# A norm's squares: the last one of each half added on VectorE, and the column sums taken from one operand

### What does this kernel compute?

```python
def _rmsnorm(x, g):
    y = xf * lax.rsqrt(jnp.mean(xf * xf, axis=-1, keepdims=True) + EPS)
    return y * g
...
for l in range(DEPTH):                       # DEPTH = 2, D_MODEL = 1024, SEQ = 512
    u = _modulate(_rmsnorm(x, norm_g[l, 0]), ada[:, 0], ada[:, 1])
    x = x + 0.5 * ada[:, 2][:, None, :] * _swiglu(u, w_ff1_up[l], w_ff1_down[l])
    u = _modulate(_rmsnorm(x, norm_g[l, 1]), ada[:, 3], ada[:, 4])
    x = x + ada[:, 5][:, None, :] * _token_mixing(u, w_in[l], ...)
    u = _modulate(_rmsnorm(x, norm_g[l, 2]), ada[:, 6], ada[:, 7])
    x = x + 0.5 * ada[:, 8][:, None, :] * _swiglu(u, w_ff2_up[l], w_ff2_down[l])
```

### Which lines change?

The square of the last tile of each half (m = 7) is now written beside that of m = 6, into the other half of `squares`, and VectorE adds it into `sq_sum` as well, so there are nine additions for each norm where there were seven. `norm_sum` then takes its columns from `sq_sum` alone, with half of the matmuls. The second half's sum moves from behind k step 1 to behind k step 2, and the semaphore counts follow.

```diff
--- before.py
+++ after.py
@@ -116,7 +116,7 @@
 FH = S // 2
 HX = KT + 2
 XS_SLOTS = 8
-SUM_K, SPREAD_K, SUM_B_K, SPREAD_B_K = 4, 4, 1, 5
+SUM_K, SPREAD_K, SUM_B_K, SPREAD_B_K = 4, 4, 2, 5
 U_STEPS = 2 * KT
 FIRST = AHEAD
 OUT_BANKS = 6
@@ -278,6 +278,10 @@
 
         def x_full(k):
             return xs[:, 2 * (k % 4):2 * (k % 4) + 2, :].rearrange("p a f -> p (a f)")
+
+        def square_at(step):
+
+            return slice(0, S) if step < KT - 2 else slice((step - KT) % 2 * FH, (step - KT) % 2 * FH + FH)
 
         def sem(name):
             return ctx.enter_context(nc.semaphore(name))
@@ -644,10 +648,10 @@
                 m, frames = ((step, slice(0, S)) if step < KT - 2
                              else (KT - 2 + (step - KT) % 2, slice(0, FH) if step < KT else slice(FH, S)))
                 act.wait_ge(x_updated, x_before(*divmod(e, 3)) - HX + step + 1)
-                added = {KT - 1: KT - 2, KT: KT - 3, KT + 1: KT - 1}.get(step, step - 1)
+                added = {KT - 1: KT - 3, KT: KT - 2, KT + 1: KT - 1}.get(step, step - 1)
                 if added > 0:
-                    act.wait_ge(squares_added, (KT - 1) * (e - 1) + added)
-                nc.scalar.activation((squares if m else sq_sum)[:, frames], x_t[:, m, frames], ACT.Square
+                    act.wait_ge(squares_added, (KT + 1) * (e - 1) + added)
+                nc.scalar.activation((squares if m else sq_sum)[:, square_at(step)], x_t[:, m, frames], ACT.Square
                                      ).then_inc(squared, 1)
 
             def square_tile(e, m):
@@ -887,7 +891,7 @@
                 for step in range(NEWTON):
                     stats_step(l, i, h, step)
 
-            def normalise(l, i, last_update=None):
+            def normalise(l, i, last_update=None, last_square=None):
 
 
                 base = (l * 3 + i) * U_STEPS
@@ -918,6 +922,8 @@
                     if last_update:
                         if q == 2:
                             last_update()
+                        if q == 3:
+                            last_square()
                         if 4 <= q < 4 + NEWTON // 3:
                             for step in range(3 * (q - 4), 3 * (q - 4) + 3):
                                 stats_step(l, i, 1, step)
@@ -938,13 +944,11 @@
 
             def add_squares(e, step):
 
-                m = KT - 2 if step >= KT - 2 else step
-                frames = slice(0, S) if step < KT - 2 else slice(0, FH) if step == KT - 2 else slice(FH, S)
-                done = {KT - 2: KT - 3, KT - 1: KT - 3}.get(step, step - 1)
-                dve.wait_ge(squared, HX * (e - 1) + (KT + 1 if step == KT - 1 else step + 1))
-                if done > 0:
-                    dve.wait_ge(squares_added, (KT - 1) * (e - 1) + done)
-                nc.vector.tensor_tensor(sq_sum[:, frames], sq_sum[:, frames], squares[:, frames], ALU.add
+                frames = slice(0, S) if step < KT - 2 else slice(0, FH) if step < KT else slice(FH, S)
+                dve.wait_ge(squared, HX * (e - 1) + step + 1)
+                if step > 1:
+                    dve.wait_ge(squares_added, (KT + 1) * (e - 1) + step - 1)
+                nc.vector.tensor_tensor(sq_sum[:, frames], sq_sum[:, frames], squares[:, square_at(step)], ALU.add
                                         ).then_inc(squares_added, 1)
 
             def close_first(l, i):
@@ -956,6 +960,8 @@
                     update(i, KT - 2 + j, bank[j], slice(0, FH))
                     if not last:
                         add_squares(e, KT - 3 + j)
+                if not last:
+                    add_squares(e, KT - 1)
 
             def close_second(l, i, j, done):
 
@@ -967,8 +973,9 @@
 
                 stats(*divmod(event(l, i) + 1, 3), 0)
                 close_second(l, i, 0, done)
-                add_squares(event(l, i) + 1, KT - 1)
-                normalise(*divmod(event(l, i) + 1, 3), lambda: close_second(l, i, 1, done))
+                add_squares(event(l, i) + 1, KT)
+                normalise(*divmod(event(l, i) + 1, 3), lambda: close_second(l, i, 1, done),
+                          lambda: add_squares(event(l, i) + 1, KT + 1))
 
             def ada_piece(l, i, half, a):
 
@@ -1376,14 +1383,9 @@
             def norm_sum(e, h):
 
 
-                pe.wait_ge(squares_added, (KT - 1) * (e - 1) + KT - 2 + h)
+                pe.wait_ge(squares_added, (KT + 1) * (e - 1) + KT - 1 + 2 * h)
                 for j in (2 * h, 2 * h + 1):
-                    mm(ps5[:, j:j + 1], sq_sum[:, j * P:(j + 1) * P], ones[:, :], start=(j == 2 * h), stop=False,
-                       skip_group_check=True)
-                pe.wait_ge(squared, HX * (e - 1) + KT + 2 * h)
-                for j in (2 * h, 2 * h + 1):
-                    last = mm(ps5[:, j:j + 1], squares[:, j * P:(j + 1) * P], ones[:, :], start=False, stop=True,
-                              skip_group_check=True)
+                    last = mm(ps5[:, j:j + 1], sq_sum[:, j * P:(j + 1) * P], ones[:, :], start=True, stop=True)
                 last.then_inc(norm_summed, 1)
 
             def norm_spread(l, i, h):
```

### What did one profiled run look like?

How to read it: one execution, slowest core, us unless ns; L and a number is a source line. 1 busy time by engine, 2 the same in 40 slices (tenths; PEclk the granted TensorE clock), 3 DMA queues, 4 the chain that set the end, 5 groups by cost and what they waited for, 6 DMA issues and landing times.

```text
span 2059.9 us, 24401 instructions
## 1 busy us (share of the span) xinstructions
PE 2033.6 (99%) x10109; PEld 1695.8 (82%) x10109; DVE 955.3 (46%) x1376; ACT 551.8 (27%) x810; POOL 675.2 (33%) x273
## 2 busy tenths in 40 slices
PE   6999999999999999999999999999999999999999
PEld 5788888897788988888898888889878888888888
DVE  4664155366646756212265633545554766221121
ACT  3222122233422322222232212223243233221221
POOL 0446354302000254544434543451100004553451
PEclk9999999999999999999999999999999999999999
DMA  8656366422224366333326555562222435333331
GB/s 271 179 167 221 99 178 209 103 72 72 82 72 144 103 190 198 102 103 101 124 62 204 179 160 153 173 201 70 73 62 67 127 113 146 98 104 82 102 109 66
DMA packets 329066, 264.78 MB, mean 129 GB/s; under 512 B 24878, under 2 KB 310910, under 8 KB 328958
## 3 DMA queue, kind: packets, MB, share of 16 engines
q1 hardware_dynamic: 327296, 262.70, 42.7%
q10 hardware_dynamic: 1662, 0.54, 0.1%
HBM read 261.11 MB, written 2.10 MB: 128 GB/s over the span
## 4 chain that ended last, share of the span: by engine, by line
PE 95%; DMA 2%; DVE 1%; SPq 1%; ACT 0%; issue 0%; POOL 0%; DVEq 0%; ACTq 0%
PE bank L1336 27%; PE bank L1338 27%; PE bank L1337 27%; PE bank L1412 1%; PE bank L1413 1%; PE bank L1416 1%; PE bank L1363 1%; PE bank L1364 1%; PE bank L1365 1%; DMA stage<-in_w_ff_up 1%; PE ps L1545 1%; PE ps L1527 1%; SPq L491 1%; DMA ada_block<-in_w_ada 1%; PE ps L1434 0%; PE ps L1503 0%
## 5 line engine op out<-in xcount | busy, mean ns | idle before, releaser
L588 POOL TENSOR_TENSOR w_lo<-stage,w_hi 128x1024 fp32r<-128x1024 f32 (+1 forms) x236 | 648.8, 2768 | 1193.8 <-ACT w_hi L639 1147.4
L1336 PE MATMUL bank<-u_hi,w_hi 128*128 128x512 f32 x1768 | 698.9, 395 | 3.8 <-POOL w_lo L588 3.5
L1338 PE MATMUL bank<-u_hi,w_lo 128*128 128x512 f32 x1768 | 689.1, 390 | 0.0
L1337 PE MATMUL bank<-u_lo,w_hi 128*128 128x512 f32 x1768 | 688.5, 389 | 0.0
L639 ACT ACTIVATE w_hi<-stage 128x1024 fp32r<-128x1024 f32 (+2 forms) x335 | 348.7, 1073 | 587.6 <-DMA stage<-in_w_ff_up 325.9
L1336 PEld LDWEIGHTS bank<-u_hi,w_hi 128*128 128x128 f32 x1768 | 332.5, 188 | 78.7 <-issue 7.3
L1337 PEld LDWEIGHTS bank<-u_lo,w_hi 128*128 128x128 f32 x1768 | 332.6, 188 | 69.6 <-issue 2.4
L1338 PEld LDWEIGHTS bank<-u_hi,w_lo 128*128 128x128 f32 x1768 | 332.2, 188 | 70.0
L1012 DVE TENSOR_TENSOR prod<-silu,bank 128x512 f32<-128x512 f32 x88 | 60.6, 688 | 505.8 <-PE bank L1338 477.8
L1336 PE MATMUL bank<-h_hi,w_hi 128*128 128x512 f32 x744 | 290.1, 390 | 0.0
L1338 PE MATMUL bank<-h_hi,w_lo 128*128 128x512 f32 x744 | 289.5, 389 | 0.0
(11 more groups left out here) (177 smaller groups left out, 1470.3 us busy)
## 6 DMA issues: line engine op xcount, KB each, us to landing
stage<-in_w_ff_up SPq DMA_DIRECT2D x176, 512.0 KB
ada_stage<-in_w_ada SPq DMA_DIRECT2D x128, 512.0 KB, 5.2
stage<-in_w_ff_down SPq DMA_DIRECT2D x32, 1408.0 KB
stage<-in_w_in SPq DMA_DIRECT2D x18, 1024.0 KB
ada_block<-in_w_ada SPq DMA_DIRECT2D x8, 1024.0 KB, 11.9
stage<-in_w_out SPq DMA_DIRECT2D x8, 1024.0 KB
stage<-in_w_in SPq DMA_DIRECT2D x16, 256.0 KB
stage<-in_w_in SPq DMA_DIRECT2D x8, 512.0 KB
```

The source lines that it names most:

```text
L588: nc.gpsimd.tensor_tensor(stage_tile(w_lo, kind, n), t, hi_tile(n, depth(kind, n)), ALU.subtract).then_inc(lo_ready, 1)
L1336: mm(bank[n % BANKS][:, :], hi[:, k, :], rhs_hi(k), start=(k == 0), stop=False)
L1337: mm(bank[n % BANKS][:, :], hi[:, k, :], rhs_lo(k), start=False, stop=False)
L1338: last = mm(bank[n % BANKS][:, :], lo[:, k, :], rhs_hi(k), start=False, stop=(k == k_n - 1))
```

### What were the times without the change?

| | before |
|---|---|
| time, median of 3 runs | 2062.22 us (2060.79 to 2062.77) |
| the profiled execution's own time | 2061.68 us |
| its span | 2059.9 us |
| granted TensorE clock, mean | 0.997 |
| TensorE (PE) busy | 2033.6 us, 99% |
| VectorE (DVE) busy | 955.3 us, 46% |
| ScalarE (ACT) busy | 551.8 us, 27% |
| GpSimd (POOL) busy | 675.2 us, 33% |
| chain that ended last | PE 95%, DMA 2%, DVE 1% |

### Faster or slower?

Run time stayed within half a per cent, up by 0.22%.

The change costs time: 2065.89 us (2064.29 to 2068.94, 22 runs) against 2061.44 us before in the same comparison (2059.75 to 2064.12, 22 runs), +4.45 us, ratio 1.0022, 95% interval 1.0016 to 1.0028.

What follows compares the result with a forecast made beforehand. TensorE was taken to set the time, its groups back to back. Second halves +3.6, mixing ends +1.4 and feed-forward ends -0.6 us gave +4.4 us, about 2066.6 us, range 2063.2 to 2069.0.

Steps and rivals of the forecast that it cites:

- The removed matmuls: Half of the column sums leave TensorE, ten sets of 0.36 us, 3.6 us off; in second halves swallowed at the spread.
- Its own term: Second half's sum, one k step later but shorter, ends 1.11 - 0.36 = 0.75 us later than before.
- The 0.9 us in five: At the second half's spread TensorE already waits five times, 0.9 us in all, for VectorE's Newton steps.
- the second halves' loss: Later sum delays VectorE's chain, TensorE idles longer at the spread: five times 0.7 to 0.75 us, about +3.6 us.
- The mixing ends: First half, two of five transitions: extra addition delays next weights' low part, Newton steps, scaled parts: 2 x 0.7 = +1.4 us.
- the feed-forward ends: First half, three transitions: there is slack, and the shorter sum gives back 0.2 us each, -0.6 us.
- The strongest way to be wrong: Later starts at the mixing's end are hidden, only second halves lose: +3.0 us, 2065.2 us, counting as no change.

### Why was the prediction right?

**The main cause** of the +4.45 us is the place of the second half's column sum, one k step later in TensorE's program. VectorE's chain of 12 Newton steps starts when that sum is done, and TensorE must wait for the chain's end to spread the result. With that one number changed in the kernel before, and neither additions nor matmuls touched, the kernel took 2066.97 us, 5.4 us more than before. With it put back in the changed kernel, all extra additions kept, it took 2060.81 us, no difference to before (ratio 0.9995, 0.9987 to 1.0004).

**The removed matmuls are not swallowed in the second halves.** The forecast counted 3.6 us for ten shorter sums and said that in the second halves this is swallowed by the wait at the spread. Its own term had them in, 1.11 - 0.36 = 0.75 us, and that was the right way: the removed matmuls stand in the sum, at the head of the chain that TensorE later waits for, so the whole chain starts sooner. With the sum moved and both operands kept, first matmul to spread grew by 1.08 us (7.57 to 8.65 us after the first mixing); with the matmuls removed as well it grew by 0.62 us (7.51 to 7.58 us before, 8.13 to 8.21 us after). So they gave back about 0.45 us each, and 5.4 us less five times 0.45 is the 3.1 us of the second halves. The matmuls' wait at the spread, 1.05 us and 1.06 us in the two kernels, is the same, since both ends of it moved. The 0.9 us in five that the forecast started from is idle time of the weight loads; a wait of the matmuls at the spread is not shown in the kernel before.

**The size of the second halves' loss.** Forecast 0.7 to 0.75 us each, 3.6 us in all; measured 0.62 us each, 3.1 us in all. The two terms were each a little off. The k step that was added is 1.08 us and not 1.11 us, the mean of two steps, of which the first, right behind a wait, takes 1.14 us (681.36 to 682.50). And the shorter sum brings VectorE's start forward by 0.44 us (sum start to Newton start 0.98 us before, 0.54 us after) and not by 0.36 us.

**The mixing ends.** In the first half at a mixing's end, 0.7 us was forecast at each of two, since the extra addition stands on VectorE ahead of the low part of the next weights, and the Newton steps behind that. The order was right: in the changed kernel the low part started 0.57 us later against the tile update ahead of it, and the next stage 0.50 us later (0.56 us at the second one). It lost less than forecast because the low part started 0.34 us after the addition did, not 0.42 us, and the square ahead of it came 0.07 us sooner after the tile update. From the spread before the mixing to the next stage's first matmul the two came out 0.74 and 0.59 us longer, 1.3 us in all, beside a forecast of 1.4 us. The traces of other runs bear this out. With the changed kernel's second-half sum put back to its old place, the same two stretches are 0.63 and 0.89 us longer than before; with only the place of the sum changed and the first halves as before, they are 0.13 and 0.03 us shorter. The time of a run with the first halves alone changed, 3.5 us more than before (1.7 to 5.4 us), doesn't settle this price.

**The step that missed: the feed-forward ends.** The forecast was that there is slack there, and that the shorter sum gives back 0.2 us at each of three, -0.6 us. They gave nothing: the stretches over the feed-forward stages are 0.04 and 0.01 us longer at the second and third of these ends. The sum is indeed 0.5 us quicker there, 4.50 us from sum to spread in place of 4.99, but TensorE now stands before it, waiting for the addition. These waits are 0.39, 1.18 and 0.37 us (one of 0.65 us before). There was no slack, because the additions ahead of the sum run beside a subtraction on GpSimd and end at a fixed time behind its end: 0.28 to 0.30 us for the one before, 0.81 to 0.82 us for the two now. The kernel before, at the third of the five transitions:

```profile
1038.75 2.39 POOL L588 TENSOR_TENSOR w_lo<-stage,w_hi 128x1024 fp32r<-128x1024 f32 x1 [2.09 <-ACT w_hi L639]
1039.47 1.95 DVE L947 TENSOR_TENSOR sq_sum<-sq_sum,squares 128x256 f32<-128x256 f32 x1
1041.48 0.60 PE L1381 MATMUL ps<-ones,sq_sum 128*128 128x1 f32 x4 [0.65 <-DVE sq_sum L947]
...
1046.47 0.60 PE L1394 MATMUL ps<-consts_s,nw_y 128*128 128x128 f32 x4
```

The changed kernel, where the two additions ahead of the sum are one row of 2.48 us:

```profile
1043.10 2.39 POOL L592 TENSOR_TENSOR w_lo<-stage,w_hi 128x1024 fp32r<-128x1024 f32 x1 [2.08 <-ACT w_hi L643]
...
1043.82 2.48 DVE L951 TENSOR_TENSOR sq_sum<-sq_sum,squares 128x256 f32<-128x256 f32 x2
...
1046.35 0.61 PE L1388 MATMUL ps<-ones,sq_sum 128*128 128x1 f32 x4 [1.18 <-DVE sq_sum L951]
...
1050.85 0.60 PE L1396 MATMUL ps<-consts_s,nw_y 128*128 128x128 f32 x4
```

The sum starts 0.34 us after GpSimd's end before (1041.14 to 1041.48) and 0.86 us after it now (1045.49 to 1046.35). That is 0.52 us later, and the quicker sum gives back 0.49 us. From GpSimd's end to the spread it is 5.34, 5.33 and 5.36 us at the three feed-forward ends before, and 5.37, 5.36 and 5.36 us after.

**The sum.** 3.1 + 1.3 + 0.05 = 4.5 us, beside 4.45 us of the medians. The forecast of +4.4 us had a term of +0.5 us too much and one of -0.6 us that wasn't there. They cancel by luck, so the total is closer than its terms.

**The strongest way to be wrong** that the forecast named was that the later starts at the mixing ends would be hidden, with +3.0 us in all. They weren't: at the start of the next stage TensorE waited 0.56 us for ScalarE's rounding of u, in place of 0.26 us.

### What carries over to other kernels?

Where a busy engine is about to wait for another, ask where the removed work stands. Removing work at the head of the chain that it will wait for pays in full (0.45 us for each second half's sum here); at a feed-forward end the sum became 0.49 us quicker too, but the addition that it now needs made it start 0.52 us later, and nothing was gained. Look in the list of waits for small but regular ones (0.9 us in five here, for the weight loads): the release behind such a wait is a chain that begins at some earlier instruction, and moving that instruction by one step of 1.08 us moved the whole engine by 1.08 us. When an extra operand must be ready before a reduction, compare when it is ready with when the consumer arrives: with the second half's sum at its old place the addition was in time at the three feed-forward ends, and at the two others TensorE waited 0.35 us for it, less than the step of 1.08 us by which the sum was moved.

### What did the runs show of the hardware that was not expected?

An addition of 128x256 on VectorE that takes 0.42 us by itself took 1.95 us in the kernel before (start 1039.47, end 1041.42), while GpSimd ran its own subtraction from 1038.75 to 1041.14. It ended 0.28 us after GpSimd did. So did the two others of its kind in that kernel, which took 1.34 and 1.38 us and ended 0.28 and 0.30 us after GpSimd's subtraction. The longer it overlapped, the longer it took, with the same end behind GpSimd's: this fits an addition that is held until GpSimd is through, and not one that runs at a lower rate. The Trainium skill, "SBUF — State Buffer", section "Who interferes with whom", has the rule: a VectorE instruction with two SBUF inputs contends with a GpSimd instruction that reads SBUF. The trace agrees, 1.95 us beside 0.42 us: both instructions read two operands from SBUF.

A matmul with a single column isn't free: two of them, four records, hold TensorE for 0.36 us (683.58 to 683.94). With the second such set dropped, VectorE's first Newton step starts 0.54 us after the sum's start in place of 0.98 us, 0.44 us sooner, which is 0.08 us more than the 0.36 us.

In two of the five other profiled executions the weights of the last feed-forward came about 1 us late at the second mixing's end (ScalarE waited 1.04 and 1.12 us). In those executions the next stage began 1.5 and 1.9 us later, counted from the spread ahead of the mixing, than in the kernel before. Whether a kernel's own timing brings this about, or chance, is open.
